# Sample-state updates and output-gate blocks in two groups of four instead of alternating, and no warm-up matmuls

### Which function is being tuned?

```python
h = rmsnorm(x, g_mix)
z = jnp.einsum('btd,dc->btc', h, w_in)      # q, f, i (= v), g, u, gate_a, gate_b
...
def step(S, xs):                            # samples: one token, carried state S0 (8, H, 128, 128)
    qt, kt, vt, lt = xs
    S = jnp.exp(lt)[..., None] * S + kt[..., None] * vt[..., None, :]
    return S, jnp.einsum('bhk,bhkv->bhv', qt, S)
...
o = rmsnorm(o, hg_norm).reshape(B, T, HG_VW) * jax.nn.silu(g_raw)
merged = jax.nn.sigmoid(gate_a) * o + jax.nn.sigmoid(gate_b) * y_pool
x = x + merged @ w_out
x = x + moe(rmsnorm(x, g_ffn), ...)         # top 4 of 32 experts
```

### Which lines change?

Fifteen matmuls of the identity into bank 6 are removed, twelve ahead of the first transposes of TensorE and three behind them. On ScalarE and VectorE the loop over samples b, which took state b and then gate block b, becomes two groups: states 0 to 3, gate blocks 0 to 3, states 4 to 7, gate blocks 4 to 7. All spreads of values are now issued behind the wait for "os", the first three together, and spread b (b > 2) ahead of decay b, after new_state(b - 3).

```diff
--- before.py
+++ after.py
@@ -721,8 +721,6 @@
                             fill_done(ins, (kind, "s", j))
 
             pe.wait_ge(s_const, 1)
-            for _ in range(12):
-                pe.matmul(bank[6][:, 0:P], ident, ident, start=True, stop=True)
             for t, half in ((0, 0), (0, 1), (1, 0), (1, 1), (2, 0)):
                 pe.wait_ge(s_rows, t + 1)
                 turn_half_rows("hT", htok, t, half)
@@ -731,8 +729,6 @@
                     pe.wait_ge(ld["gple"], 16)
                     pe.wait_ge(ld["gmix"], 16)
                     fill_done(pe.transpose(bank[7][:, 0:32], lgin[0:32, :], ident[0:32, 0:32]), ("lb",))
-            for _ in range(3):
-                pe.matmul(bank[6][:, 0:P], ident, ident, start=True, stop=True)
             wait_turned("hT")
 
 
@@ -1432,17 +1428,18 @@
                     ins = act.activation(s0[:, b, h, :], s0[:, b, h, :], ACT.Copy, scale=fs[:, h, b:b + 1])
                 ins.then_inc(s_decay, 1)
 
-            act.wait_ge(s_vrows, 16)
-            for b in range(2):
-                spread_values(b)
             wait_filled(act, ("os",))
-            spread_values(2)
-            for b in range(NS):
-                decay(b)
-                gate_blocks([b])
-                if 1 <= b <= NS - 3:
-                    act.wait_ge(s_snew, b)
-                    spread_values(b + 2)
+            for n in range(2):
+                for b in range(4 * n, 4 * n + 4):
+                    if b == 0:
+                        act.wait_ge(s_vrows, 16)
+                        for m in range(3):
+                            spread_values(m)
+                    elif b > 2:
+                        act.wait_ge(s_snew, b - 2)
+                        spread_values(b)
+                    decay(b)
+                gate_blocks(range(4 * n, 4 * n + 4))
             merge_gate_blocks(range(4))
             act.wait_ge(s_prep, 5)
             for t in range(2):
@@ -1741,9 +1738,10 @@
                                                    ks[:, h, b:b + 1], s0[:, b, h, :], ALU.mult, ALU.add)
                 ins.then_inc(s_snew, 1)
 
-            for b in range(NS):
-                new_state(b)
-                gate_blocks([b])
+            for n in range(2):
+                for b in range(4 * n, 4 * n + 4):
+                    new_state(b)
+                gate_blocks(range(4 * n, 4 * n + 4))
             wait_drained(dve, ("gf",))
             merge_gate_blocks(range(4))
             dve.wait_ge(s_sczero, 1)
```

### Where does the old version spend its time?

The page is one execution under the profiler, slowest core; times in us unless marked ns, Lnnn a source line. Parts: engine busy times, 40 slices in busy tenths (PEclk is TensorE's granted clock), DMA queues, the critical chain, the costliest instruction groups (busy, mean ns, idle before and its releaser), DMA issues.

```text
span 1283.1 us, 15835 instructions
## 1 busy us (share of the span) xinstructions
PE 1220.4 (95%) x6326; PEld 603.5 (47%) x6326; DVE 340.2 (27%) x685; ACT 170.9 (13%) x434; POOL 48.5 (4%) x129
## 2 busy tenths in 40 slices
PE   8999999999999999999899998989898989999996
PEld 7858888856334343343424343333333342434333
DVE  3154445433321222212122122122121212212124
ACT  3136204011110000001000000000010100011013
POOL 2221000200000000000000000000000000000001
PEclk9999999998999999999999999999999999999998
DMA  9847713597989999999999999999999999999961
GB/s 346 283 144 261 267 67 114 219 350 286 423 356 421 422 420 421 422 421 422 422 421 421 422 422 422 421 422 422 422 422 421 423 422 421 422 421 421 421 257 36
DMA packets 79782, 460.98 MB, mean 359 GB/s; under 512 B 8158, under 2 KB 9235, under 8 KB 30842
## 3 DMA queue, kind: packets, MB, share of 16 engines
q1 hardware_dynamic: 74512, 445.18, 84.9%
q0 software_dynamic: 3280, 10.75, 2.6%
q10 hardware_dynamic: 1946, 4.43, 1.0%
HBM read 454.41 MB, written 6.39 MB: 359 GB/s over the span
## 4 chain that ended last, share of the span: by engine, by line
PE 75%; DMA 21%; DVE 2%; SPq 1%; issue 0%; ACT 0%; POOLq 0%; POOL 0%; DVEq 0%
PE bank L1139 38%; DMA arena<-in_w_down_dram 19%; PE bank L703 9%; PE bank L1194 5%; PE bank L745 4%; PE bank L1047 3%; PE bank L684 2%; DMA arena<-in_w_up_dram 2%; PE bank L1057 1%; PE bank L1249 1%; PE bank L1160 1%; PE bank L1267 1%; PE bank L895 1%; PE bank L919 1%; DVE arena L2013 1%; PE bank L1065 1%
## 5 line engine op out<-in xcount | busy, mean ns | idle before, releaser
L1139 PE MATMUL bank<-arena 128*64 128x512 f32 x3072 | 678.7, 596 | 37.3 <-DMA arena<-in_w_up_dram 25.4
L1139 PEld LDWEIGHTS bank<-arena 128*64 128x64 f32 x3072 | 221.6, 137 | 475.8 <-issue 470.4
L703 PE MATMUL bank<-arena 128*128 128x264 f32 x512 | 116.9, 390 | 0.0
L703 PEld LDWEIGHTS bank<-arena 128*128 128x128 f32 x512 | 97.5, 192 | 17.2 <-issue 0.2
L2025 DVE TENSOR_TENSOR arena<-bank,arena 128x512 f32<-128x512 f32 (+1 forms) x92 | 59.0, 683 | 73.2 <-PE bank L1194 72.8
L1047 PEld LDWEIGHTS bank<-arena 128*128 128x128 f32 x512 | 64.4, 200 | 25.3 <-issue 25.1
L1194 PE MATMUL bank<-arena 128*128 128x512 f32 (+1 forms) x192 | 75.0, 602 | 0.0
L2007 DVE TENSOR_SCALAR arena<-bank 128x512 f32<-128x512 f32 x32 | 20.6, 686 | 197.2 <-PE bank L1139 197.2
L2018 DVE COPY arena<-bank 128x512 f32<-128x512 f32 x16 | 11.1, 692 | 232.4 <-PE bank L1139 232.4
L1047 PE MATMUL bank<-arena 128*128 128x128 f32 x512 | 70.1, 291 | 0.0
L1989 DVE TENSOR_SCALAR arena<-bank 128x512 f32<-128x512 f32 x32 | 20.6, 686 | 178.5 <-PE bank L1139 178.5
(11 more groups left out here) (262 smaller groups left out, 726.1 us busy)
## 6 DMA issues: line engine op xcount, KB each, us to landing
arena<-in_w_gate_dram SPq DMA_DIRECT2D x128, 1024.0 KB, 26.5
arena<-in_w_up_dram SPq DMA_DIRECT2D x128, 1024.0 KB, 26.5
arena<-in_w_down_dram SPq DMA_DIRECT2D x126, 1024.0 KB, 26.2
arena<-in_w_in_dram SPq DMA_DIRECT2D x14, 2048.0 KB, 11.4
out_dram<-arena POOLq DMA_DIRECT2D x9, 512.0 KB, 7.3
arena<-in_state_hgrn_dram POOLq DMA_DIRECT2D x8, 512.0 KB, 8.8
arena<-sample_values ACTq DMA_DIRECT2D x8, 512.0 KB, 9.2
arena<-in_w_out_dram SPq DMA_DIRECT2D x4, 1024.0 KB, 8.2
```

Of the source, the lines that this page charges most:

```text
L703: ins = pe.matmul(job_bank(name)[:, 0:T], w[:, k, (c % 4) * P:(c % 4 + 1) * P], hT[:, k, :], start=(k == 0), stop=(k == KD - 1))
L1139: ins = pe.matmul(out[c][hp(one), :], src[:, k * P + CAP * one:k * P + CAP * one + CAP], w[one][:, j, halves(c)], start=(first and k == 0) ...
```

### How long did it take before?

| | |
|---|---|
| time, median of 3 runs | 1279.99 us (1277.74 to 1284.89) |
| the profiled execution's own time | 1284.89 us |
| its span | 1283.1 us |
| TensorE (PE) busy | 1220.4 us, 95% |
| VectorE (DVE), ScalarE (ACT), GpSimd (POOL) busy | 340.2, 170.9, 48.5 us |
| chain that ended last | PE 75%, DMA 21%, DVE 2% |
| granted TensorE clock in 40 slices, tenths | 9999999998999999999999999999999999999998 |
| DMA | 460.98 MB, 359 GB/s over the span |

### What did the forecast say?

The prediction took TensorE to bound the kernel up to the experts, summed stalls, lower clock and missing warm-ups as 12 + 5 = 17 us, and forecast 1296 us, range 1287 to 1306, slower 91%.

### Did it help?

Slower: a run takes 0.69% more time than it did.

| | before | after |
|---|---|---|
| time, median | 1279.92 us (1277.74 to 1284.89) | 1290.06 us (1287.83 to 1291.11) |
| ratio, 95% interval | | 1.0069 (1.0042 to 1.0097) |
| profiled execution's own time | 1284.89 us | 1288.42 us |
| its span | 1283.1 us | 1286.7 us |
| TensorE busy | 1220.4 us, 95% | 1213.5 us, 94% |

The kernel is slower by 0.7%, 9 to 10 us.

A forecast was written before the change was run, and what follows sets the result against it.

The forecast's parts named there:

- The sum: Whole kernel: 12 us for both stalls and lower clock after them, plus 5 us, gives 17 us, as the prediction wrote it.
- That the stretch is bound by TensorE and any stall there counts in full: Up to the experts TensorE bounds the kernel: twelve blocks of 3.58 us each without a gap, between 105.18 and 148.09 us.
- First stall: TensorE waits ahead of gT4 for gT0's drain, behind update 3 ending at 124 to 127 us: 5 to 8 us.
- Second stall: TensorE waits ahead of gaT0 for gT4's drain, behind two landings and two updates in series: 5 to 9 us more.
- Low clock behind the stalls: TensorE after the stalls: a lower clock was to cost about 2 us.
- Warm-up matmuls: Kernel start: without the fifteen matmuls at most the clock is lower for the first microseconds, 0 to 4 us, likeliest 2.
- Not given back: From 605 us the chain lies on expert weight transfers, which start later by the same amount, so the delay stays.
- The strongest way to no change: Spreads land in some 4 us, stalls total 3 us, transfers hide the rest: 1283 us; within half a per cent 7%.

### Why was the prediction right in direction and too high in size?

The main cause of the slowdown is that TensorE, which works without a gap in this stretch, came to wait for VectorE to drain its banks. The twelve blocks gT0 to 7 and gaT0 to 3 share four banks, so gT4 needs gT0 drained and gaT0 needs gT4 drained. These drains now stand behind four sample-state updates each, and the updates wait for spreads, the DMAs that copy a sample's values to all partitions and are still landing. The waits were 2.09 and 4.59 us, and the low clock behind the second took another 1.7 us; with 0.3 us at the start that is 8.7 us of the 8.96 us by which TensorE came later to the score matmuls behind the blocks, and the time rose by 9 to 10 us (1279.92 to 1290.06 us, ratio 1.0069). With the grouping alone the kernel took 1290.2 us (ratio 1.0089). With the same grouping but the spreads issued as soon as their buffers were free, or nearly so, the waits were 0.35 and 0.78 us and it took 1281.33 us (ratio 1.0005, 0.9989 to 1.0021), beside 1280.47 us of before.

- **The sum: its terms do not add up to it.** It put 12 us for the two stalls and 5 us for the clock and the warm-up matmuls, 17 us, and forecast 16 more than before. The middles of its two ranges give 6.5 + 7 = 13.5 us, and 2 + 2 = 4 us; two landings of 6 to 9 us and two updates are 16 to 22 us and not 19 to 23. Measured were 6.7 us of waits and 2.0 us of the rest in the profiled execution; the change was between half and two thirds of the forecast.
- **That the stretch is bound by TensorE and any stall there counts in full: right.** The twelve blocks ran 42.92 us without a wait before. The 8.96 us at the score matmuls were still there when the last product ahead of the router was added to x (288.26 us before, 297.20 us after: 8.94 us).
- **First stall (ahead of gT4), put at 5 to 8 us: the step that failed most; it measured 2.09 us.** The prediction put the landing of spread 3 in series behind update 0, with 6 to 9 us, and update 3's end at 124 to 127 us. Spread 3 was issued at 114.96 us and landed 4.2 us later, just as update 2 ended, and update 3 began at 119.20. So the four updates ran back to back, from 112.74 to 121.39 us. What made this stall was the 7.2 us from the issue of spread 0 (105.51 us) to its update, plus 8.65 us of updates. With spreads 0 and 1 issued ahead of the samples' sum again, the wait fell to 0.26 us, though the time (1289.15 us) did not fall measurably.
- **Second stall (ahead of gaT0), put at 5 to 9 us: right in kind, just under its range, 4.59 us, but the chain behind it was another.** The prediction had two landings and two updates in series, the landings those of spreads 4 and 7. Spread 4 was indeed issued late, at 121.97 us, because ScalarE's fourth gate waits for VectorE's first drain, and VectorE sat idle 8.29 us for it. But spread 7 (4.7 us to land) did not hold update 7: the chain was the one landing of spread 5, 11.5 us, and then three updates without a gap, 6.39 us from 134.19 us. A longer landing stood in for the second one, so that the size came out near is in part luck. With spreads 3 to 7 left out this wait vanished, and the kernel took 1283.74 us. So the two stalls together were 6.7 us where the sum had 12.
- **Low clock behind the stalls, put at 2 us, with no row to size it: right, 1.7 us.** It came behind the second stall only, where the group gaT0 to 3 (64 matmuls) took 15.99 us; after the stall of 2.09 us the 64 matmuls of gT4 to 7 took 14.48 us, at full speed. In the other variants of the kernel gaT0 to 3 took 16.04, 16.17 and 17.26 us after waits of 3.23, 2.90 and 3.81 us, and 14.48 us after one of 0.78 us. The Trainium skill, TensorE: Matmul & The Clock Gate, section "What's actually happening", says that the array falls to half its clock when it has been idle and returns to full speed after sustained work; the trace agrees, with 1.00 granted up to the wait, 0.50 in 141 to 143 us and 1.00 again in 145 to 147 us.
- **Warm-up matmuls, put at 0 to 4 us, likeliest 2: the range right.** Without them alone the kernel took 1280.74 us, ratio 1.0008 (0.9994 to 1.0022), about 1 us, though an interval up to 2.8 us does not rule out the 2. The prediction read the first microseconds from a page whose slices are 32.1 us long, and overlooked that the last slice shows 8 tenths too. The q blocks of the changed kernel began 0.29 us later and took the same 57.20 us.
- **Not given back: right.** The medians differ by 10.1 us, no less than the 8.96 us of the stretch. The profiled execution of before lost some 3 us in the router's steps, at a granted clock of 0.50 in 296 to 300 us, and some 1.5 us near its end, at 0.82 in 1215 to 1220 us, where the kernel after ran at 1.00; that is most of why the two spans differ by 3.6 us only.
- **The strongest way to no change (spreads land in 4 us, stalls of 3 us in all): half true.** Spread 3 did land in 4.2 us and spread 7 in 4.7. Spreads 4, 5 and 6, issued within 1.7 us, did not: they took 9.1, 11.5 and 12.4 us, with the DMA engines at 399 GB/s from 125 to 130 us, against 247 GB/s from 115 to 120 us. The Trainium skill, DMA: Bandwidth & Descriptors, section "Queues, rings and completion order", says that each DMA engine takes turns between the queues that have work. These numbers fit with it, and so does the kernel before, where spreads 5 to 7 went out one at a time and still took 9.1 to 9.4 us; how much of a landing is the other queues' traffic and how much the spreads beside it, no run separates.

Which engine's order did it? With VectorE's order alone grouped, and ScalarE alternating as before, the waits were 2.14 and 2.90 us and the kernel took 1286.57 us (ratio 1.005): VectorE's order suffices for 0.5 of the 0.9% that the grouping of both cost, as it also holds back ScalarE's fourth gate and the spread behind it. The waits were as long with both grouped (1.82 and 3.23 us), so what makes up the rest is open. Open too is a part of the grouping's cost: its traced execution came 6.8 us later to the score matmuls, while its median is 10.7 us over that of the kernel before.

### What carries over to other kernels?

When an engine both frees banks for a saturated TensorE and does work that waits for transfers, put the freeing between the waits, or issue the transfers so early that they land before the drains are late: the same grouping cost 0.9% or nothing that could be measured, by the time of issue of the spreads alone. To size such a stall, follow the chain from the issue of the first transfer through each engine's back-to-back work, and take a landing time from the traffic of that very moment, not from the median: here it was 4.2 to 12.4 us in one stretch. A single profiled execution can be some microseconds off by its clock alone, so compare spans stage by stage and sizes by medians.

### What did the runs show of the hardware?

- Without the warm-up matmuls the first four transposes took 1.09 us instead of 0.66 us. In an execution in which the q blocks took 59.06 us instead of 57.20 us, their matmuls in 12 to 16 us took 666 ns each, against 391 ns; yet the granted clock reads 1.00 in all of these stretches. The Trainium skill, TensorE: Matmul & The Clock Gate, section "Seeing it yourself", warns that such clock records are not always reliable; here the durations tell what the records of the first microseconds do not.
- The same kernel code loses or keeps 1.9 us in the q blocks (57.20 us in two profiled executions without warm-ups, 59.05 and 59.06 us in two others). In the router's small matmuls the kernel before ran at 0.50 and the kernel after at 1.00. So where the clock changes differed from one traced execution to the next, in work that the edits left alone.
- In the stretch of the blocks 64 matmuls took 14.48 us after each of six waits of TensorE, of 0.26 to 2.14 us; after waits of 2.90, 3.23, 3.81 and 4.59 us they took 16.17, 16.04, 17.26 and 15.99 us. Among these four the cost did not grow with the wait.
